# A hybrid attention layer on eight cores: squares summed on GpSimd before TensorE, key weights in one load, and three steps of attention moved

**Profile.** How to read it: one execution, slowest core, us unless ns; L and a number is a source line. 1 busy time by engine, 2 the same in 40 slices (tenths; PEclk the granted TensorE clock), 3 DMA queues, 4 the chain that set the end, 5 groups by cost and what they waited for, 6 DMA issues and landing times.

```text
span 527.1 us, 9291 instructions; the slowest of 8 cores (521.3 to 527.1 us)
## 1 busy us (share of the span) xinstructions
PE 493.5 (94%) x3542; PEld 468.5 (89%) x3542; DVE 366.6 (70%) x702; ACT 278.1 (53%) x554; POOL 62.7 (12%) x77
## 2 busy tenths in 40 slices
PE   2689999999999999999989999889999999989995
PEld 0679999999999999999989998779889898889974
DVE  2786467478887767699999885744666644677665
ACT  3346236556666568656755775433433334754362
POOL 1000000334343000069103100000000000000000
PEclk9989699999999999999999999999999999989998
DMA  7999743787687776455757645000223120445742
GB/s 201 312 335 316 232 143 104 230 289 251 214 294 244 262 255 201 156 166 155 252 173 240 181 141 160 0 2 2 80 81 121 39 83 1 160 123 160 237 119 80
DMA packets 25229, 89.54 MB, mean 170 GB/s; under 512 B 3297, under 2 KB 3681, under 8 KB 24418
## 3 DMA queue, kind: packets, MB, share of 16 engines
q1 hardware_dynamic: 25186, 88.96, 52.7%
HBM read 84.75 MB, written 4.19 MB: 169 GB/s over the span
## 4 chain that ended last, share of the span: by engine, by line
PE 53%; DVE 14%; ACT 3%; issue 3%; DVEq 0%; ACTq 0%
PE psum L1610 15%; PE psum L1611 15%; PE psum L1612 14%; DVE w_lo L785 4%; PE psum L1746 3%; ACT f_hi L910 2%; DVE lat L1298 2%; PE psum L1730 2%; PE psum L1732 2%; DVE f_lo L785 1%; DVE qt_lo L785 1%; PE psum L1691 1%; DVE m_a L1574 1%; DVE e_t L1572 1%; PE psum L1788 1%
## 5 line engine op out<-in xcount | busy, mean ns | idle before, releaser
L1610 PE MATMUL psum<-h_lo,w_hi 128*128 128x256 f32 (+1 forms) x472 | 135.7, 287 | 1.7 <-DVE w_lo L785 1.2
L1611 PE MATMUL psum<-h_hi,w_lo 128*128 128x256 f32 (+1 forms) x472 | 134.9, 286 | 0.0
L1612 PE MATMUL psum<-h_hi,w_hi 128*128 128x256 f32 (+1 forms) x472 | 134.2, 284 | 0.0
L1610 PEld LDWEIGHTS psum<-h_lo,w_hi 128*128 128x128 f32 x472 | 89.1, 189 | 2.8 <-issue 2.7
L1611 PEld LDWEIGHTS psum<-h_hi,w_lo 128*128 128x128 f32 x472 | 89.0, 189 | 0.1
L1612 PEld LDWEIGHTS psum<-h_hi,w_hi 128*128 128x128 f32 x472 | 88.8, 188 | 0.0
L785 DVE TENSOR_TENSOR w_lo<-raw,w_hi 128x1024 fp32r<-128x1024 f32 (+1 forms) x60 | 74.2, 1238 | 19.6 <-ACT w_hi L910 19.0
L910 ACT ACTIVATE w_hi<-raw 128x1024 fp32r<-128x1024 f32 (+1 forms) x60 | 62.2, 1036 | 10.4 <-PE psum L1612 8.1
L1458 DVE TENSOR_REDUCE row_max<-psum 128x1 f32<-128x512 f32 (+3 forms) x40 | 24.4, 611 | 41.4 <-PE psum L1732 27.5
L1083 ACT ACTIVATE pt_hi<-psum 128x512 fp32r<-128x512 f32 (+3 forms) x38 | 21.0, 554 | 53.9 <-PE psum L1746 53.9
L1610 PE MATMUL psum<-kn_lo,pt_hi 128*128 128x256 f32 x136 | 41.3, 304 | 1.8 <-DVE pt_lo L785 1.0
(11 more groups left out here) (264 smaller groups left out, 1252.1 us busy)
## 6 DMA issues: line engine op xcount, KB each, us to landing
raw<-in_w SPq DMA_DIRECT2D x46, 512.0 KB, 4.8
raw_b<-in_w SPq DMA_DIRECT2D x21, 512.0 KB, 6.1
ada_raw<-in_wada SPq DMA_DIRECT2D x16, 512.0 KB, 12.1
raw<-in_xt SPq DMA_DIRECT2D x16, 512.0 KB, 9.9
raw<-in_xall SPq DMA_DIRECT2D x9, 512.0 KB, 5.2
raw<-in_wada SPq DMA_DIRECT2D x8, 512.0 KB, 4.1
raw<-in_mo SPq DMA_DIRECT2D x8, 512.0 KB, 4.4
raw<-in_wo SPq DMA_DIRECT2D x8, 512.0 KB, 3.7
```

The costliest lines, as they stand in the source:

```text
L1610: pe.matmul(out_, a[0], b[1], start=start, stop=False)
L1611: pe.matmul(out_, a[1], b[0], start=False, stop=False)
L1612: return pe.matmul(out_, a[0], b[0], start=False, stop=stop)
```

**Old kernel.**

| | value |
|---|---|
| measured | 526.28 us |
| profiled execution | 528.89 us; span of its slowest core 527.1 us, of all cores 521.3 to 527.1 us |
| granted TensorE clock, mean | 0.981 on that core, 0.981 to 0.991 on all |
| busy | TensorE 94%, VectorE 70%, ScalarE 53%, GpSimd 12% |
| chain that ended last | TensorE 53%, VectorE 14%, ScalarE 3% |
| DMA, 10 to 60 us | 312 to 322 GB/s |
| TensorE idle for a low part of a key block | 11.5 us for `x_lo`, 2.4 us for `w_lo` (until 29.4 us) |
| ScalarE idle for the key weights' load | 2.8 us |

**Task.**

```python
shift, scale, gate = split(c @ w_ada + b_ada, 3)
h = rms_norm(x, g_pre) * (1 + scale) + shift
a_v, a_b, a_c, a_z, q_lat, kv_lat, k_rope, b_z, gate_a, gate_b = split(h @ w_in)
y_a = (silu(a_z) * a_b * causal_conv3(a_c * a_v)) @ w_conv_out
q = rms_norm(q_lat, g_q) @ w_uq               # 8 heads, 128 + 64 rotary
kv = rms_norm(kv_lat, g_kv) @ w_ukv           # keys and values from a 256-wide latent
y_b = (silu(b_z) * causal_attention(q, kv, rope(k_rope))) @ w_mla_out
m = sigmoid(gate_a) * y_a + sigmoid(gate_b) * y_b
out = x + gate * rms_norm(m @ w_out, g_post)
```

**Change tried.** Six edits. The key weights come in one load of three transfers in place of two halves of three. GpSimd adds the eight rows of squares in a tree of three additions, and `oss` is one matmul for each of three column blocks in place of eight (a float32 matmul runs as two passes). The small loads of positions and gains are issued behind the last `xt` block. The key transposes of the last group go from unit 0 of attention to the starts of units 2 and 3, and their split to unit 3. The gate row's first half is multiplied at the last unit's first sums, in bank 0, and its second half goes to bank 6; both are copied where they fall due. VectorE makes the low part of the first value weights ahead of the last output's subtraction.

```diff
@@
 SLOTS = 7
 RING_SLOT = 2
 EARLY = 6
-HALF_K = KD // 2
-
-KEY_LOADS = [("ada", 0), ("kw", 0), ("xt", 0), ("ada", 1), ("xt", 1), ("ada", 2), ("xt", 2), ("ada", 3), ("xt", 3), ("kw", 1),
+
+KEY_LOADS = [("ada", 0), ("kw", 0), ("xt", 0), ("ada", 1), ("xt", 1), ("ada", 2), ("xt", 2), ("ada", 3), ("xt", 3),
              ("ada", 4), ("xt", 4), ("ada", 5), ("xt", 5), ("ada", 6), ("ada", 7), ("xt", 6), ("xt", 7), ("xt", 8), ("xo", 0),
              ("ada", 8), ("ada", 9), ("xt", 9), ("ada", 10), ("ada", 11), ("xt", 10), ("ada", 12), ("xt", 11), ("ada", 13),
              ("xt", 12), ("ada", 14), ("xt", 13), ("ada", 15)]
@@
 MODULATE = {3: (0, 1), 4: (2, 3), 5: (4, 5), 6: (6, 7)}
 OL_EARLY = SB - 2
 F_EARLY = 2
+GG_BANK = (0, 6)
 
 
 
@@
         done = late
         late = []
         for i in range(max(len(GROUPS[u]) + 1, n_s)):
+            if (u, i) == (2, 0):
+                steps += [("key", 0, a) for a in range(KL)]
+            if (u, i) == (3, 0):
+                steps.append(("key", 0, KL))
             if i < n_s:
                 steps.append(("scores", u, i))
             if i < len(GROUPS[u]):
                 steps.append(("turn", u, i))
-            if u == len(A_UNITS) - 1 and i == len(GROUPS[u]):
+            if u == len(A_UNITS) - 1 and i == 1:
                 steps.append(("gg", 0, 0))
             if 1 <= i <= len(GROUPS[u]):
                 steps.append(("sum", u, i - 1))
-                if (u, i) == (0, 1):
-                    steps += [("key", 0, a) for a in (*range(KL), KL)]
-                if (u, i) == (0, 2):
+                if (u, i) == (3, 2):
                     steps.append(("split", 0, 0))
                 if i in (1, 2) and u in MODULATE:
                     steps.append(("modulate", u, MODULATE[u][i - 1]))
@@
         pos_in = sem("pos_in")
         raw_in = sems("raw_in", DEEP)
         ada_in = sems("ada_in", ADA_RAW)
-        kw_in = sems("kw_in", 2)
+        kw_in = sem("kw_in")
         ma_out = sem("ma_out")
         zg_out = sem("zg_out")
         gb_out = sem("gb_out")
@@
         kw_up = sem("kw_up")
         kw_low = sem("kw_low")
         own_sq = sem("own_sq")
+        sq_tree = sem("sq_tree")
         ro_step = sem("ro_step")
         ro_root = sem("ro_root")
         shift_done = sem("shift_done")
@@
                 row = i if i < KD else i - KD
                 sp.dma_start(ada_raw[i % ADA_RAW][:], wada[2 * row + 1 - i // KD]).then_inc(ada_in[i % ADA_RAW], 16)
 
-            def load_keys(half):
-
-                first, end = half * HALF_K, (half + 1) * HALF_K
-                for a in range(KL):
-                    cols = slice(a * D + first * P, a * D + end * P)
-                    sp.dma_start(kw_raw[:, cols], kvw[:, cols]).then_inc(kw_in[half], 16)
-                cols = slice(KL * D + first * ROPE, KL * D + end * ROPE)
-                sp.dma_start(kw_raw[:, cols], kvw[:, cols]).then_inc(kw_in[half], 16)
+            def load_keys():
+
+                for cols in (slice(0, D), slice(D, KL * D), slice(KL * D, KD * KVW)):
+                    sp.dma_start(kw_raw[:, cols], kvw[:, cols]).then_inc(kw_in, 16)
 
             def load(s):
                 kind, i = t = TILES[s]
@@
                 if t[0] == "ada":
                     load_ada(t[1])
                 elif t[0] == "kw":
-                    load_keys(t[1])
+                    load_keys()
                 elif t[0] == "xo":
                     sp.dma_start(h_f[:], xo).then_inc(xo_in, 16)
                 else:
                     load(TILE_AT[t])
-            sp.wait_ge(p_full, unit("oss", 0) + 1)
-            sp.dma_start(half_mask[:], hmask.to_broadcast([P, HALO])).then_inc(pos_in, 16)
-            sp.dma_start(pos_i[:], pos).then_inc(pos_in, 16)
-            sp.dma_start(inv_f[:], invf.to_broadcast([P, HALF])).then_inc(pos_in, 16)
-            sp.dma_start(gkv_row[:], gkv.to_broadcast([P, KV_LORA])).then_inc(pos_in, 16)
             for s, t in enumerate(TILES):
                 if t in KEY_LOADS:
                     continue
                 load(s)
+                if t == ("xt", SB - 1):
+                    sp.wait_ge(p_full, unit("oss", 0) + 1)
+                    sp.dma_start(half_mask[:], hmask.to_broadcast([P, HALO])).then_inc(pos_in, 16)
+                    sp.dma_start(pos_i[:], pos).then_inc(pos_in, 16)
+                    sp.dma_start(inv_f[:], invf.to_broadcast([P, HALF])).then_inc(pos_in, 16)
+                    sp.dma_start(gkv_row[:], gkv.to_broadcast([P, KV_LORA])).then_inc(pos_in, 16)
 
                 if t == SPILL_M:
                     for j in range(KD):
@@
                                              ALU.add)
                 ins.then_inc(key_turned, 1)
 
+            pool.wait_ge(own_sq, KD)
+            for n, half in enumerate((4, 2, 1)):
+                if n:
+                    pool.wait_ge(sq_tree, n)
+                pool.tensor_tensor(squares[:, 0:half, :], squares[:, 0:half, :], squares[:, half:2 * half, :],
+                                   ALU.add).then_inc(sq_tree, 1)
             for step in range(TAB_STEPS):
                 if step >= 1:
                     pool.wait_ge(p_full, FIRST + step)
@@
 
             def key_high(k):
 
-                if k % HALF_K == 0:
-                    act.wait_ge(kw_in[k // HALF_K], 16 * (KL + 1))
+                if k == 0:
+                    act.wait_ge(kw_in, 16 * (KL + 1))
                 act.wait_ge(col_step, k + 2)
                 act.activation(by_latent(kw_hi[:, k, 0:KV_LORA]), key_weights(kw_raw, k), ACT.Identity,
                                scale=a_col[:, k:k + 1])
@@
                                    ACT.Copy).then_inc(khi_r, 1)
                 elif what == "split":
                     extra("split_high", SB // 4 - 1)
+                elif what == "gg" and i == 0:
+                    act.wait_ge(gg_full, 1)
+                    act.activation(gg[:, 0:CH], psum[:, GG_BANK[0], :], ACT.Copy).then_inc(gg_up, 1)
                 elif what == "softmax" and u + 1 < len(A_UNITS):
                     exponentials(u + 1, 0, EXP_AHEAD if len(A_UNITS[u + 1]) == 1 else len(CHUNKS[u + 1]))
 
 
-            for i in range(2):
-                act.wait_ge(gg_full, i + 1)
-                act.activation(gg[:, i * CH:(i + 1) * CH], psum[:, 2 + i, :], ACT.Copy).then_inc(gg_up, 1)
+            act.wait_ge(gg_full, 2)
+            act.activation(gg[:, CH:D], psum[:, GG_BANK[1], :], ACT.Copy).then_inc(gg_up, 1)
             for f in range(F_EARLY, 4):
                 prepare(W_TILES[W_FINAL + f])
             for h in range(HEADS):
@@
                     k = TURNS[what, u, i]
                     src = psum[:, 4 + k % 2, 0:KL * P].rearrange("p (a h r) -> p a h r", a=KL, r=RUN)
                     cols = slice(i * RUN, (i + 1) * RUN)
+                    if i == SB - 1:
+                        prepare(W_TILES[W_FINAL])
                     dve.wait_ge(late_hi, i - OL_EARLY + 1)
                     for a in range(KL):
                         ins = subtract(dve, ol_lo[:, a, :, cols], src[:, a], ol_hi[:, a, :, cols])
@@
                     dve.wait_ge(zg_in, 16)
                 dve.tensor_tensor(o_g[:, h, :], psum[:, h % 4, 0:OWN], zgate2[:, h, :], ALU.mult).then_inc(f_free[h % 4], 1)
 
-            for f in range(F_EARLY):
-                prepare(W_TILES[W_FINAL + f])
+            prepare(W_TILES[W_FINAL + 1])
             for h in range(HEADS):
                 gated(h)
                 if h in (1, 3):
@@
                         wait_free(pe, unit("qlat", k))
                         ins = pe.matmul(o[:, 0:OWN], ones[:], q_sq[:, k, :], start=k == 0, stop=k == KQ - 1)
                 elif kind == "oss":
-                    pe.wait_ge(own_sq, KD)
+                    pe.wait_ge(sq_tree, 3)
                     for b, first in enumerate(EXT_AT):
-                        for k in range(KD):
-                            ins = pe.matmul(o[:, b:b + 1], squares[:, k, first:first + P], ones[:, 0:1], start=k == 0,
-                                            stop=k == KD - 1, skip_group_check=True)
+                        ins = pe.matmul(o[:, b:b + 1], squares[:, 0, first:first + P], ones[:, 0:1], start=True, stop=True,
+                                        skip_group_check=True)
                 elif kind == "orb":
                     pe.wait_ge(ro_step, 6)
                     for b, first in enumerate(EXT_AT):
@@
                     ins.then_inc(t_full, 1)
                 elif what == "gg":
                     pe.wait_ge(diag_ready, 3)
-                    for s in range(4):
-                        pe.wait_ge(s_free[s], SCORE_USES[s])
+                    if i == 0:
+                        pe.wait_ge(s_free[0], SCORE_USES[0])
+                    else:
+                        pe.wait_ge(acc_free, SB - 1)
                     for m in range(4):
-                        ins = pe.matmul(psum[:, 2 + i, m * P:(m + 1) * P], ones[:], diag[:, 4 * i + m, :], start=True,
```

(6 more changed lines are left out.)

**Outcome.** The edit saved 1.2% of the run time.

The kernel after takes 519.72 us (median, 519.48 to 520.38) against 525.95 us beside it: a ratio of 0.9882, 95% interval 0.9862 to 0.9901, so 6.2 us less, between 5.2 and 7.3 us. The forecast was 516.3 us with a range of 512.5 to 521.0, and the sum behind it 11.0 us.

The account below looks back on a forecast made before the run. TensorE was taken to set the time wherever the change acts. Gains of 8.4 + 0 + 1 + 1.2 + 0.4 = 11.0 us, of which 10 were taken, gave 516.3 us, range 512.5 to 521.0.

Parts of the forecast that it names:

- The tree: Sum of squares: GpSimd's additions replace most TensorE passes; gain 6.8 + 2.4 - 0.8 = 8.4 us, the largest term.
- removed passes: Sum of squares on TensorE: 48 passes of 7.82 us become six of about 1 us, 6.8 us gained.
- regained clock: Key block behind the squares: 24 matmuls cost about 3.5 us instead of 5.9 if the clock holds, 2.4 us gained.
- waiting for GpSimd: Before the squares' matmuls: tree ends between 53 and 54.5, TensorE arrives at 53.8 and waits 0 to 1 us; 0.8 counted.
- only waited there: Around the sum of squares: VectorE and ScalarE were taken as merely waiting, so they move along; no separate size.
- The start: Key weight load: 0.65 MB, 2 us, comes ahead of the first blocks, absorbed by 2.4 us idle before block 3; 0 counted.
- Attention and its end: Attention through the first value product: terms of 1 us, 1.2 us and 0.4 us gained.
- moved key transposes: Attention: moving them removes gaps such as 0.98 us behind kT_lo, though new ones can open; 1 us gained.
- early low part: End of attention: last weights' first low part made before the last output's subtraction; some 1.2 of TensorE's 2.39 us wait goes.
- early gate product: End of attention: fills an idle stretch, but its 0.6 us copy sits in ScalarE's busy queue; 0.4 us gained.
- The way named to a slower kernel: Squares and start: late tree, idle TensorE, low clock through following blocks, 2 us start not absorbed; about 528 us; slower 0.03.

**Why the prediction was right in its range and too high in its largest term.**

The main cause of the gain is the sum of squares: 48 TensorE passes of 7.82 us became six. With the tree alone undone (GpSimd adding nothing, 48 passes again) the ratio to the kernel before was 0.9968 instead of 0.9882, so the tree is worth 4.5 of the 6.2 us measured. The rest is attention and its end.

- **The tree, said to be worth 8.4 us: the step that failed.** The forecast took 6.8 us of removed passes and 2.4 us of regained clock, less 0.8 us of waiting for GpSimd. The step that failed is that wait, by the tree's length: it was put at 4.1 to 5.6 us, from additions elsewhere in the trace, and took 6.9 to 7.4 us. TensorE arrived 5.1 us behind the tree's start (forecast: 5.0), and so waited 2.0 us on six cores and 2.4 on two.
- **Why the tree was long.** The forecast held that VectorE "only waited there". It does wait while the 48 passes run, but the tree runs ahead of them, where VectorE was busy for 2.72 of 4 us in the kernel before. GpSimd's additions and VectorE's operations on two operands in SBUF held each other up: a one-column VectorE operation took 2.52 us instead of 0.16 and ended with GpSimd's first addition. With VectorE made to wait until the tree was done, the additions took 2.68, 1.43 and 0.81 us and the tree 5.08 us, TensorE's wait was 0.1 us, and the first product with h came 3.1 us earlier than in the kernel after. The page "SBUF — State Buffer" of the Trainium skill, in "SBUF: two separate sides", says that the port pair of the two engines goes to one instruction as a whole and that "the other fully blocks"; the trace agrees. The Trainium skill's "GPSIMD Engine Reference", section 3.1, gives 4497 ns for an addition of 2,048 float32 elements per partition, by which 1,152 would be an estimated 2.5 us; the 2.68 us measured with VectorE quiet is close.
- **The clock, said to be regained: wrong on six of eight cores.** Behind the idle time and the six passes the granted clock went to 0.50, the 1.2 GHz level, on the slowest core until about 61 us. With the sum of squares moved behind the next key block, so that TensorE had work while GpSimd added, the same six passes left it at 1.00 on every core from 20 to 70 us, and the ratio went from 0.9882 to 0.9818: 3.4 us. That is most of what separates the tree's 4.5 us from the 8.4 forecast. How it divides follows from single cores, counted from TensorE's arrival at the squares to its first product with h: 30 us on every core where VectorE kept quiet and neither wait nor fall came; 31.5 and 31.9 us on the two cores that waited and kept their clock; 33.1 to 35.1 us on the six whose clock fell. Before, it was 37.3 to 39.0 us. So the removed passes and the regained clock were sized about right: without the wait they give 7.3 to 9.0 us of this stretch, against 9.2 forecast.
- **The start, one load of the key weights in place of two halves, said to cost nothing: right by the stages.** The first key product came 2 us later, at 17.4 us, but TensorE reached the sum of squares at 51.0 us against 50.8 us on the median core. With the key weights loaded in two halves again the first product with h came at 83.8 us against 83.9. The timed difference, 1.3 us in favour of the halves, is within the intervals, so a small cost stays open.
- **Attention and its end, said to give 1 us for the moved key transposes, 1.2 for the early low part and 0.4 for the early gate product: somewhat too high.** With these edits undone together the stages lost 0.9 us within attention and 1.0 us behind its last transpose; by the timed runs it was 3.1 us, or 1.6 us against a second timing of the kernel after. What each is worth alone was not measured. Two reasons were off. The gap behind `kT_lo`, 1.0 us, did not go but moved along with the transposes, and what went was 1.4 us of waiting for `probs`. And at the end the wait for the first value product went from 2.39 to 1.42 us, as the last outputs' low part became the last to arrive.
- **The way named to a slower kernel** was that the tree ends late, TensorE idles and the clock stays low. That did happen, but it took back 3.4 us of a larger gain, not all of it; and the start's 2 us were absorbed.

The parts gave 4.5 + 1.9 = 6.4 us, against 11.0 us summed. That the total, 519.72 us, still lies in the range is owed to a range that reached up to 521.0 us, not to the sum.

**What to carry to other kernels.**

Work taken off TensorE and put on a slower engine is worth its removal only if that engine ends before TensorE arrives: subtract the two times, core by core, and give TensorE its next block in between if the difference isn't clearly positive. Cost a GpSimd operation by what VectorE runs beside it: here each waited for whole operations of the other. A wait in front of a few short passes can cost more than its own length again in a lower clock (here 3.2 us behind a wait of 2.4 us), on some of the cores, and the slowest core sets the time.

**What the runs showed of the hardware that was not expected.**

- A single-column VectorE addition took 2.52 us beside a GpSimd addition of 3.25 us, and 0.16 us elsewhere; a VectorE pass over 1,024 columns took 2.44 us instead of 1.22 beside additions of 2.35 and 1.65 us.
- The clock fell on all eight cores while 48 passes of one column ran without idle time in front of them, and it didn't fall with six such passes in a busy stream; with six passes behind 2.0 to 2.4 us of idle time it fell on six of eight, and on seven when the same kernel was profiled again. On the slowest core most of the six passes already ran slower, 0.35 us each against 0.25 us on the cores that kept their clock.
- In the profile of the kernel whose sum of squares stands one block later, cores 4 and 5 had a granted clock of 0.81 from 460 us on while core 3 had 1.00, and were 3 to 5 us longer than the rest (the span of core 4 was 516.3 us, of the six others 511.1 to 512.9 us). So even a slowest core can owe part of its time to its clock in a stage that no edit touched.
